# One exp over four PSUM banks per attention unit, skipped halo columns and a new order around the first and last attention items, in an eight-core decoder trunk

### Which function is being tuned?

```python
def pool_mixer(h, w_in, w_group, scale, w_out):       # layers 0, 1
    u, z = jnp.split(h @ w_in, 2, axis=-1)
    p = causal_multiscale_pool(u).reshape(B, S, N_POOL_GROUPS, GROUP_WIDTH)   # windows 2, 4, 8, 16
    y = jnp.einsum('bsgc,gcd->bsgd', p, w_group).reshape(B, S, A_WIDTH) * scale
    return (y * jax.nn.silu(z)) @ w_out

def swa_sink_mixer(h, kb, vb, pos_bias, mask, w_in, sinks, w_out):   # layers 2, 3
    q, z = jnp.split(h @ w_in, 2, axis=-1)            # 16 heads of 64, 2 K/V heads
    ...
        s = jnp.einsum('bqhgd,bkhd->bhgqk', qn, kn).astype(jnp.float32) + pos_bias
        ...
        p = p / (jnp.sum(p, axis=-1, keepdims=True) + jnp.exp(sink - m))
        return jnp.einsum('bhgqk,bkhd->bqhgd', p.astype(vn.dtype), vn)
    ...
    return (o * jax.nn.silu(z)) @ w_out

for l in range(DEPTH):
    shift, scale, gate = jnp.split(c_act @ ada_w[l] + ada_b[l], 3, axis=-1)
    h = modulate(rmsnorm(x, norm_g[l]), shift, scale)
    y = ...                                           # pool_mixer or swa_sink_mixer
    x = x + gate[:, None, :] * y
return rmsnorm(x, final_g)
```

### Which lines change?

- The two exps of a unit become one over banks 0 to 3, which waits for both score groups and for both products of the unit before, and releases both halves at its end. The last item's own loop keeps two, except for its first unit.
- In the first stage of each pooling layer the leading columns that nothing reads are left out: 16 of z and the projection in layer 0; 16 of u and 32 of z and the projection in layer 1.
- In pass -1 the squares of item 1 start two units earlier, its norm sum stands after the first gate group (before: the fourth), VectorE makes four of the eight h tiles, and the K and V groups of item 1, which stood in pass 0, stand behind the gate groups.
- The final norm's sum of an item of layer 3 stands one unit later, and some squares move.
- The four VectorE pieces of an adaLN job stand behind channel groups 0, 1, 1, 2 (before: 1, 1, 2, 2).
- Two output groups of item 14 stand ahead of the last item's loop, its others one unit earlier, and eight ScalarE copies of item 14 stand behind the last item's norm instead of between its squares.

```diff
+def skipped(l, t):
+    return ((0, 16), (16, 32))[l] if t == 0 else (0, 0)
...
-FILL = {0: (("rb", LAST - 1, 0), ("rb", LAST - 1, 1)), 1: (("rb", LAST - 1, 2), ("rb", LAST - 1, 3)),
-        2: (("rb", LAST - 1, 4),), 3: (("rb", LAST - 1, 5),), 4: (("rb", LAST - 1, 6),), 5: (("rb", LAST - 1, 7),),
-        6: (("rb", LAST, 0, 0), ("rb", LAST, 0, 1)), 7: (("st", "F", LAST - 1), ("rb", LAST, 0, 2), ("rb", LAST, 0, 3))}
+PRE = (("rb", LAST - 1, 0), ("rb", LAST - 1, 1))
+FILL = {0: (("rb", LAST - 1, 2), ("rb", LAST - 1, 3)), 1: (("rb", LAST - 1, 4),), 2: (("rb", LAST - 1, 5),),
+        3: (("rb", LAST - 1, 6),), 4: (("rb", LAST - 1, 7),), 5: (), 6: (("rb", LAST, 0, 0), ("rb", LAST, 0, 1)),
+        7: (("st", "F", LAST - 1), ("rb", LAST, 0, 2), ("rb", LAST, 0, 3))}
 V_NG, V_KVG, V_FG, V_AS = 0, 32, 40, 48
...
+Z_BANK = (0, 6, 2, 3, 1, 0, 6, 7)
...
-        return {7: range(8)}
+        return {5: (0, 1, 2), 6: (3, 4, 5), 7: (6, 7)}
     if i + 1 < 8:
         return {2: (0, 1), 3: (2,), 4: (3, 4, 5), 5: (6,), 7: (7,)}
-    return {2: (0,), 3: (1,), 4: (2,), 5: (3,), 6: (4, 5), 7: (6, 7)}
+    return {3: (0, 1), 4: (2,), 5: (3, 4), 6: (5,), 7: (6, 7)}
...
-            if u == 1 and i - 1 >= 8:
+            if u == 2 and i - 1 >= 8:
                 group(("st", "F", i - 1), "p")
-            if 0 <= i + 1 < 8:
+            if 0 <= i + 1 < 8 and i:
...
-            if c == (0 if attn else 3) and i + 2 < NI:
+            if c == 0 and i + 2 < NI:
                 group(("st", i + 2), (1,))
...
+        if i < 0:
+            group(("k", 1), "p")
+            group(("v", 1), "p")
...
         if f == "halo":
             return [("kv", c) for c in range(8)]
+        if f == ("B", 1):
+            return [("kv", c) for c in range(8)] + [("h", c) for c in range(0, 8, 2)]
...
-                            i_ = pe.matmul(pb[:, b, :T], lhsT=w[:, k * 512 + j * 128:k * 512 + (j + 1) * 128],
-                                           rhs=h[:, k, :T], start=(k == 0), stop=(k == 7))
+                            i_ = pe.matmul(pb[:, b, ulo:T], lhsT=w[:, k * 512 + j * 128:k * 512 + (j + 1) * 128],
+                                           rhs=h[:, k, ulo:T], start=(k == 0), stop=(k == 7))
...
-                            i_ = pe.matmul(pb[:, b, :T],
+                            i_ = pe.matmul(pb[:, b, zlo:T],
                                            lhsT=w[:, 4096 + k * 512 + j * 128:4096 + k * 512 + (j + 1) * 128],
-                                           rhs=h[:, k, :T], start=(k == 0), stop=(k == 7))
+                                           rhs=h[:, k, zlo:T], start=(k == 0), stop=(k == 7))
...
-                        i_ = pe.matmul(pb[:, b, :T], lhsT=w[:, (kk % 8) * 1024 + c * 128:(kk % 8) * 1024 + (c + 1) * 128],
-                                       rhs=m[:, kk, :T], start=(n == 0), stop=(n == 15))
+                        i_ = pe.matmul(pb[:, b, zlo:T], lhsT=w[:, (kk % 8) * 1024 + c * 128:(kk % 8) * 1024 + (c + 1) * 128],
+                                       rhs=m[:, kk, zlo:T], start=(n == 0), stop=(n == 15))
...
-                    if u == 1 and i - 1 >= 8:
+                    if u == 2 and i - 1 >= 8:
                         norm_sum(("st", "F", i - 1), ("F", i - 1))
-                    if 0 <= i + 1 < 8:
+                    if 0 <= i + 1 < 8 and i:
...
                             pv(i, 7)
-                    if c == (0 if attn else 3) and i + 2 < NI:
+                    if c == 0 and i + 2 < NI:
                         norm_sum(("st", i + 2), ("B", i + 2))
...
+                if i < 0:
+                    k_group(1, TB)
+                    v_group(1, TB)
...
+            for key in PRE:
+                out_b(key[1], key[2])
...
+            def expo2(i, u):
+                act.wait_ge(s_mm, MM[("s", i, u, 1)])
+                if EX[(i, u, 0)] > 2:
+                    act.wait_ge(s_pt, EX[(i, u, 0)] - 1)
+                act.activation(out=pe_[:].rearrange("p a b -> p (a b)"), in_=pb[:, 0:4, :].rearrange("p a b -> p (a b)"),
+                               func=AF.Exp, scale=0.125).then_inc(s_ex, 2)
...
-                        expo(i, u + 1, 0)
-                        expo(i, u + 1, 1)
+                        expo2(i, u + 1)
...
+                    if u == 0 and i - 1 >= 8:
+                        for c in range(6, 8):
+                            act.wait_ge(s_rb, RB[(i - 1, c)])
+                            squares_b(("F", i - 1), c, xq[(i - 1) % 2])
+                    if u == 2 and i - 1 >= 8:
...
-                for c in range(8):
+                for c in range(0, 8, 2 if i < 0 else 1):
                     if i + 2 < NI:
                         shifted(("B", i + 2), "h", c, h, layer_of(i + 2), TB)
...
-                    expo(i + 1, 0, 0)
-                    expo(i + 1, 0, 1)
+                    expo2(i + 1, 0)
...
-                    for c in range(4, 8):
+                    for c in range(4, 6):
                         act.wait_ge(s_rb, RB[(i, c)])
                         squares_b(("F", i), c, xq[i % 2])
...
-                if u >= 1:
-                    for key in FILL[u - 1]:
-                        if key[:2] == ("rb", LAST - 1):
-                            act.wait_ge(s_rb, RB[key[1:]])
-                            squares_b(("F", LAST - 1), key[2], xq[(LAST - 1) % 2])
+                for key in (FILL[u - 1] if u else PRE):
+                    if key[:2] == ("rb", LAST - 1):
+                        act.wait_ge(s_rb, RB[key[1:]])
+                        squares_b(("F", LAST - 1), key[2], xq[(LAST - 1) % 2])
...
-                    if hf == 1:
-                        x = xq[(LAST - 1) % 2][:, c, :]
-                        act.wait_ge(s_yp, c + 1)
-                        act.activation(out=x, in_=x, func=AF.Copy,
-                                       scale=vecs_sb[:, V_FG + c:V_FG + c + 1]).then_inc(s_yg, 1)
...
                 act.activation(out=rs[:, ts], in_=pb[:, BANK[("st",) + f], 0:256], func=AF.Ln, bias=epsb[:],
...
                 act.activation(out=rs[:, ts], in_=rs[:, ts], func=AF.Exp, scale=-0.5).then_inc(s_rs, 1)
+            for c in range(8):
+                x = xq[(LAST - 1) % 2][:, c, :]
+                act.wait_ge(s_yp, c + 1)
+                act.activation(out=x, in_=x, func=AF.Copy, scale=vecs_sb[:, V_FG + c:V_FG + c + 1]).then_inc(s_yg, 1)
...
-                        dve.tensor_tensor(out=m[:, g * 4 + 2 * jp:g * 4 + 2 * jp + 2, :T], in0=yb[:, :, 16:16 + T],
-                                          in1=sz[:, sl + 2 * jp:sl + 2 * jp + 2, :T], op=ALU.mult).then_inc(s_m, 1)
-                    if gi in (1, 2) and (l, t, 0) in VJOBS:
-                        ad_job(VJOBS[(l, t, 0)], 2 * gi - 2)
-                        ad_job(VJOBS[(l, t, 0)], 2 * gi - 1)
+                        dve.tensor_tensor(out=m[:, g * 4 + 2 * jp:g * 4 + 2 * jp + 2, zlo:T], in0=yb[:, :, 16 + zlo:16 + T],
+                                          in1=sz[:, sl + 2 * jp:sl + 2 * jp + 2, zlo:T], op=ALU.mult).then_inc(s_m, 1)
+                    if (l, t, 0) in VJOBS:
+                        for k in ((0,), (1, 2), (3,), ())[gi]:
+                            ad_job(VJOBS[(l, t, 0)], k)
...
-                    if u == 0 and i - 1 >= 8:
+                    if u == 1 and i - 1 >= 8:
                         add_squares(("F", i - 1), 1, xsq2, TB)
...
+                if i < 0:
+                    dve.wait_ge(s_mm, MM[("zb", 0, 7)])
+                    dve.wait_ge(s_tmp, TMP[(("B", 1), 7)])
+                    dve.wait_ge(s_ad, AD[("ad", 2, 5)])
+                    for c in range(1, 8, 2):
+                        dve.tensor_scalar(out=h[:, c, :], in0=xn[:, c, :], scalar1=gs[:, 16 + c:17 + c],
+                                          scalar2=mods[:, shift_col(2) + c:shift_col(2) + c + 1],
+                                          op0=ALU.mult, op1=ALU.add).then_inc(s_hd, 1)
+                    kv_out(1, TB)
+                    v_out(1, TB)
...
+            for key in PRE:
+                residual_b(key[1], key[2])
...
+                if u == 6:
+                    add_squares(("F", LAST - 1), 0, xsq, TB)
+                    add_squares(("F", LAST - 1), 1, xsq2, TB)
```

More of the change, by code:

```diff
@@ L36 @@
 LAST = NI - 1
-FILL = {0: (("rb", LAST - 1, 0), ("rb", LAST - 1, 1)), 1: (("rb", LAST - 1, 2), ("rb", LAST - 1, 3)),
-        2: (("rb", LAST - 1, 4),), 3: (("rb", LAST - 1, 5),), 4: (("rb", LAST - 1, 6),), 5: (("rb", LAST - 1, 7),),
-        6: (("rb", LAST, 0, 0), ("rb", LAST, 0, 1)), 7: (("st", "F", LAST - 1), ("rb", LAST, 0, 2), ("rb", LAST, 0, 3))}
+PRE = (("rb", LAST - 1, 0), ("rb", LAST - 1, 1))
+FILL = {0: (("rb", LAST - 1, 2), ("rb", LAST - 1, 3)), 1: (("rb", LAST - 1, 4),), 2: (("rb", LAST - 1, 5),),
+        3: (("rb", LAST - 1, 6),), 4: (("rb", LAST - 1, 7),), 5: (), 6: (("rb", LAST, 0, 0), ("rb", LAST, 0, 1)),
+        7: (("st", "F", LAST - 1), ("rb", LAST, 0, 2), ("rb", LAST, 0, 3))}
 V_NG, V_KVG, V_FG, V_AS = 0, 32, 40, 48
-Z_BANK = (0, 6, 2, 3, 0, 1, 6, 7)
```

(26 more changed lines are left out.)

### Where does the old version spend its time?

One profiled execution on the slowest core, in us unless ns is written; L12 is line 12 of the kernel. 1 busy time (PEld: TensorE's weight loads), 2 busy tenths in 40 slices (PEclk: granted clock), 3 DMA queues, 4 the chain that ended last, 5 costly groups with the idle time before them and its releaser, 6 DMA issues.

```text
span 2473.2 us, 41013 instructions; the slowest of 8 cores (2467.0 to 2473.2 us)
## 1 busy us (share of the span) xinstructions
PE 2344.8 (95%) x13898; PEld 1148.9 (46%) x14022; DVE 1698.4 (69%) x2586; ACT 1357.7 (55%) x2054; POOL 52.1 (2%) x88
## 2 busy tenths in 40 slices
PE   2999999999999999999999999799999999999986
PEld 1444444444445444444444454344444444444444
DVE  0656665787788767888788873556666666777656
ACT  2544444444344543444434346777777677777764
POOL 1000000000000000000000000000000000000001
PEclk7999999999999999999999999899999999999998
DMA  9963433223327724223442366122333752233311
GB/s 178 171 138 68 103 89 89 56 77 98 96 47 188 146 62 98 46 69 81 98 83 50 78 145 173 69 103 103 106 129 132 178 140 70 103 120 120 134 72 69
DMA packets 50472, 258.25 MB, mean 104 GB/s; under 512 B 6624, under 2 KB 27104, under 8 KB 33120
## 3 DMA queue, kind: packets, MB, share of 16 engines
q1 hardware_dynamic: 40048, 181.70, 21.5%
q0 software_dynamic: 10224, 73.93, 19.1%
HBM read 257.05 MB, written 72.48 MB: 133 GB/s over the span
## 4 chain that ended last, share of the span: by engine, by line
PE 77%; DVE 13%; issue 4%; ACT 3%; DMA 2%; DVEq 0%; another core or an unknown queue 0%; POOL 0%; ACTq 0%; POOLq 0%
PE pb L645 16%; PE pb L612 14%; PE pb L618 12%; PE pb L707 8%; PE pb L746 8%; PE pb L725 8%; DVE sA L1169 3%; DVE m L1188 3%; PE pb L678 2%; PE pb L691 2%; PE pb L521 2%; DMA W<-ada 2%; DVE sB L1169 2%; DVE sB L1182 1%; DVE aux L1091 1%
## 5 line engine op out<-in xcount | busy, mean ns | idle before, releaser
L612 PE MATMUL pb<-h,W 128*128 128x476 bf16 (+1 forms) x2304 | 474.3, 365 | 10.8 <-DMA W<-wz 7.7
L645 PE MATMUL pb<-m,W 128*128 128x476 bf16 (+1 forms) x2304 | 469.9, 362 | 9.5 <-DVE m L1188 9.5
L618 PE MATMUL pb<-h,W 128*128 128x476 bf16 (+1 forms) x2304 | 471.5, 363 | 0.0
L612 PEld LDWEIGHTS pb<-h,W 128*128 128x128 bf16 x2304 | 225.4, 98 | 248.2 <-issue 15.7
L645 PEld LDWEIGHTS pb<-m,W 128*128 128x128 bf16 x2304 | 222.3, 97 | 250.8 <-issue 15.1
L894 ACT ACTIVATE v<-pb,vecs_sb 128x476 f32<-128x476 f32 (+1 forms) x256 | 167.4, 654 | 309.7 <-PE pb L612 309.5
L618 PEld LDWEIGHTS pb<-h,W 128*128 128x128 bf16 x2304 | 225.1, 98 | 234.7
L970 ACT ACTIVATE pe<-pb 128x1024 bf16<-128x1024 f32 x256 | 247.9, 1021 | 58.5 <-PE pb L678 55.8
L916 ACT ACTIVATE sz<-pb 128x476 bf16<-128x476 f32 (+1 forms) x288 | 159.4, 563 | 182.3 <-PE pb L618 178.4
L725 PE MATMUL pb<-h,W 128*128 128x512 bf16 x961 | 232.3, 382 | 11.8 <-ACT q L986 5.5
L746 PE MATMUL pb<-h,W 128*128 128x512 bf16 x1008 | 227.8, 381 | 11.3 <-ACT szb L1009 10.4
(11 more groups left out here) (131 smaller groups left out, 2364.3 us busy)
## 6 DMA issues: line engine op xcount, KB each, us to landing
xn<-x SPq DMA_DIRECT2D x16, 2048.0 KB, 9.0
xq<-x SPq DMA_DIRECT2D x16, 2048.0 KB, 8.8
aux<-adaT POOLq DMA_DIRECT2D x22, 1024.0 KB, 10.2
x<-xq SPq DMA_DIRECT2D x16, 1024.0 KB, 11.0
xA<-xT SPq DMA_DIRECT2D x8, 1904.0 KB, 9.3
x<-xA SPq DMA_DIRECT2D x16, 952.0 KB, 3.8
xA<-x SPq DMA_DIRECT2D x8, 1904.0 KB, 8.8
y<-xq SPq DMA_DIRECT2D x14, 1024.0 KB, 4.0
```

The source lines that it names most:

```text
L612: i_ = pe.matmul(pb[:, b, :T], lhsT=w[:, k * 512 + j * 128:k * 512 + (j + 1) * 128], rhs=h[:, k, :T], start=(k == 0), stop=(k == 7))
L618: i_ = pe.matmul(pb[:, b, :T], lhsT=w[:, 4096 + k * 512 + j * 128:4096 + k * 512 + (j + 1) * 128], rhs=h[:, k, :T], start=(k == 0), stop=( ...
L645: i_ = pe.matmul(pb[:, b, :T], lhsT=w[:, (kk % 8) * 1024 + c * 128:(kk % 8) * 1024 + (c + 1) * 128], rhs=m[:, kk, :T], start=(n == 0), sto ...
```

### What were the times without the change?

| what | value |
|---|---|
| time, three runs | median 2473.85 us (2472.35 to 2581.92) |
| the profiled execution | 2474.51 us; span of its slowest core 2473.2 us |
| TensorE matmul (PE) busy | 2344.8 us, 95% of the span |
| VectorE (DVE), ScalarE (ACT) busy | 1698.4 us (69%), 1357.7 us (55%) |
| granted TensorE clock, mean of a core | 0.986 to 0.989 |
| chain that ended last | PE 77%, DVE 13%, issue 4%, ACT 3%, DMA 2% |
| the exps of the units, L970 | 256, 247.9 us, mean 1021 ns |

### Faster or slower?

The kernel now needs 0.54% more time.

| | before | after |
|---|---|---|
| median time, five runs each | 2473.85 us | 2486.62 us (2485.17 to 2487.28) |
| ratio, 95% interval | | 1.0054 (1.0038 to 1.0070) |
| profiled execution, its span | 2474.51, 2473.2 us | 2485.17, 2483.6 us |
| PE, DVE, ACT busy | 2344.8, 1698.4, 1357.7 us | 2345.1, 1693.9, 1337.5 us |
| exps of the units | 256 of 1021 ns | 121 of 1877 ns, and the last item's pairs |

The kernel became slower by half a per cent, outside the range of 2438 to 2473 us. ScalarE is busy 20 us less; the granted clock of TensorE is 0.99 in both.

A forecast was written before the change was run, and what follows sets the result against it. TensorE was taken to bound the kernel nearly everywhere, with ScalarE as full in attention units. A loss of 11 us against 29 given back summed to -18: 2456 us, 8 in 10 between 2438 and 2473.

The forecast's parts named there:

- the ring through the one buffer: Attention units: the single buffer's products must finish before the next exp, about 3.5 us a unit against 3.08; +11 us together.
- What is given back: Savings outside the exp: first attention item's wait -9, mixer output's waits -5, skipped columns -6, kernel end -9; 29 us.
- the K and V groups of layer 2: First attention layer: these groups lengthen two units per item and hide part of the loss, leaving about 0.6 us an item.
- its rival: Strongest way to slower: every unit of items 0 to 14 pays the full 0.45 us, 47 us against 29 back: 2492 us.
- The skipped columns: Leading columns left out of the pooling layers' first stages, at 0.43 ns a column: -6 us.
- The waits of the pooling output on VectorE's product: Mixer output: these 9.5 us lose about half, one adaLN piece fewer standing ahead of the last group: -5 us.
- The way into the attention items: Ahead of the first attention item: TensorE's 11.2 us wait shrinks through shared h shifts, earlier norm, K and V groups: -9.
- The end of the kernel: Eight copies leave the chain, some 6 us, and two projection groups fill the hole before the last item: -9 in all.

### Why was the prediction wrong?

It forecast 2456 us, 18 below the kernel before; measured were 2486.6, 13 above. Of the loss one mechanism was named, the ring through the one buffer, and another, the late start of VectorE's products, was not; the loss was 11 us in the forecast and 32 on the chip. What is given back was put at 29 us and was about 19.

The main cause of the slower time is the one exp over four banks. With two exps put back and all else of the change kept, the kernel took 2452.5 to 2454.9 us; with the one exp put alone into the kernel before it took 2507.5. It saves 0.06 us of ScalarE in each unit (1.88 us for two exps of 1.94 together) and holds VectorE's first product back by nearly a whole exp. The fourteen inner passes of the attention items took 786.2 us with two exps and 816.9 with one, and they tell apart what these 31 us are.

- *The late start of the products, 17 us.* VectorE used to multiply the first half while ScalarE took the second exp. Now both products follow the exp, then the normalization of the unit before, then the gate; the normalization frees the PSUM banks that TensorE's next product with V needs, the gate those of its transposes. Two exps with separate halves, but with VectorE made to wait for the second, took 803.2 us for the passes (on the cores whose granted clock did not fall; 807.6 on the profiled one, where it fell to 0.81 five times). In a unit of layer 3 the product with V then starts 0.36 us after the normalization ends; in the kernel before it stood 0.76 us behind it, waiting only for its place behind the q group. The forecast did not see this path at all.
- *The ring through the one buffer, 10 us.* Each exp waits for both products of the unit before, and these wait for that unit's exp: exp 1.88, handoff 0.17, products 1.29, handoff 0.10 make 3.44 us a unit, where TensorE needs 3.08. The forecast had this ring, at 3.5 us. With a second buffer for the exp's result exps no longer wait for products and the passes fall from 816.9 to 807.1 us.
- *The remaining 4 us*, between 803.2 and 807.1, come with the one long exp as well; which of its other effects they are (it waits for both score groups, holds four banks to its end, keeps the q copy behind it) stays open.

*The step that hid the loss.* The forecast let the K and V groups of layer 2 cover the ring, 0.6 us a pass left over, and put layer 3 at 1 us. With the one exp put alone into the kernel before a pass of layer 2 grew from 56.7 to 59.4 us, one of layer 3 from 57.2 to 59.2. The K and V groups need a PSUM bank that VectorE's gate empties, and the gate is late: in the changed kernel a K group waits 0.27 us and a V group 0.31, and the spacing of the scores over them grew from 4.81 to 5.24 us and from 4.87 to 5.34. At the end of each pass the last but one transpose waits 0.8 us for the gate, 12.0 us in all, where no such wait stood before. A longer stretch of work for TensorE hides a late VectorE only if that work does not itself wait for VectorE. The price that the forecast gave to its rival, 0.45 us for every unit or 47 us, was above the measured 32 to 35, and 11 was below.

*What is given back, term by term.* The skipped columns were right: in the first stage of layer 1 TensorE is busy 4.2 us less, where 10,240 columns at 0.43 ns make 4.4; the stage is 3.7 us shorter, since 0.5 us is a new wait for VectorE's product. The waits of the pooling output on VectorE's product went from 9.5 to 6.7 us, for 5 forecast. The way into the attention items, from the first q group to the first gate eviction of pass 0, is 4.0 us shorter in the changed kernel and 5.8 with two exps, for 9 forecast: TensorE still waits 3.8 us for the K group's input and 3.5 for the first exp. Part of this gain is the clock, which the forecast did not price: during the wait of 11.2 us the granted clock fell to the lower level (1.2 GHz), where a product with V took 1.08 us in place of 0.65; over this stretch its mean was 0.90 before and 0.96 after. The end of the kernel, forecast at -9, gave nothing (+0.3). The new order of item 14's output groups goes with 2.8 us less up to the last residual. But moving the eight copies behind the last norm, which did leave the norm's chain (it starts 1.4 in place of 5.3 us after the last residual), makes item 14's stores late, and the last item's stores are issued behind them: 18.7 us from the last residual to the end, 15.7 before. With the copies put back it was 15.3 us and the kernel took 2483.3 us, in one run. The forecast took the chain of waits at its word and did not ask what the copies release. What it did not price either is a gain in layer 3, where the final norm's sum and some squares stand later: with two exps a pass takes 56.1 in place of 57.2 us. No run separates the two moves.

The Trainium skill says in "Perfetto Trace Analysis", section "Optimizing Scalar/DVE Operations", that larger operations can help a saturated engine, and that if ScalarE and VectorE "aren't saturated, but are causing bubbles on other engines, breaking up instructions may allow work to be completed sooner". This case's traces agree with the second half: splitting the 1.88 us exp gives 31 us back in the passes. They bound the first half: ScalarE was all but full in a unit of the kernel before (busy 3.03 of 3.08 us), and grouping still lost.

### What carries over to other kernels?

Before two instructions of a producer are made one, ask what the first of them used to release, and follow that engine's program order to everything behind it: here a saving of 0.06 us a unit delayed products, normalization and gate, and with them the PSUM banks of the products with V, the transposes and the K and V groups. A second buffer opened the ring but left the delay; the early release of the first half did away with both. And when work is moved off the chain that ended last, look at what that work itself releases and at what stands behind it in the issuing engine's order.

### What did the runs show of the hardware?

Two exps of 1024 columns one after the other take 1.94 us and one of 2048 takes 1.88, and the record of one of 1024 is 1.02: of the 0.16 us that do not grow with the columns (2 x 1.02 - 1.88) a pair pays only 0.06 a second time. VectorE's products behave alike: two in a row take 1.29 us, one alone 0.69. Of the 0.36 us from the normalization's end to the product with V the profile shows mostly 0.2 us as "issue", and names no engine; that the product waits for the normalization is seen from the constant gap, and from one place in pass 0 where the same 0.36 us stands under VectorE's normalization. TensorE's granted clock was not only at its two levels: in one execution it fell to 0.81 on four of the eight cores, two or five times in the passes of layer 3, for 4.5 to 4.9 us each.
